# First feed-forward of a two-block transformer kernel: order of the chunk-end work on ScalarE and VectorE, and the places of two low halves

**Trace summary.** How to read it: one execution, slowest core, us unless ns; L and a number is a source line. 1 busy time by engine, 2 the same in 40 slices (tenths; PEclk the granted TensorE clock), 3 DMA queues, 4 the chain that set the end, 5 groups by cost and what they waited for, 6 DMA issues and landing times.

```text
span 2004.8 us, 24000 instructions
## 1 busy us (share of the span) xinstructions
PE 1964.1 (98%) x9572; PEld 1617.0 (81%) x9572; DVE 1318.2 (66%) x1817; ACT 938.7 (47%) x1293; POOL 110.1 (5%) x120
## 2 busy tenths in 40 slices
PE   8999999999999999999999999999999999999998
PEld 7887788878888878888788687888888878888876
DVE  6857647566544868787868978743444466858676
ACT  5637633456324545454542635542323353544555
POOL 0004300221000000000010300000000000000000
PEclk9999999999999999999999999999999999999999
DMA  4320023211423241505043123223232325233122
GB/s 136 112 79 21 22 84 98 92 63 64 147 85 105 85 147 43 168 22 168 22 147 99 49 79 101 85 84 104 85 105 88 102 105 168 63 105 127 42 99 81
DMA packets 164509, 184.47 MB, mean 92 GB/s; under 512 B 6823, under 2 KB 125862, under 8 KB 164398
## 3 DMA queue, kind: packets, MB, share of 16 engines
q1 hardware_dynamic: 161070, 175.03, 27.3%
q10 hardware_dynamic: 2624, 5.78, 0.9%
q0 software_dynamic: 704, 2.13, 0.4%
HBM read 180.81 MB, written 2.12 MB: 91 GB/s over the span
## 4 chain that ended last, share of the span: by engine, by line
PE 89%; DVE 6%; ACT 2%; issue 2%; DMA 0%; POOL 0%; DVEq 0%; SPq 0%; ACTq 0%; POOLq 0%
PE ps L570 27%; PE ps L571 27%; PE ps L572 27%; PE ps L694 2%; PE ps L729 1%; DVE WL L2275 1%; PE ps L710 1%; PE ps L766 1%; DVE X L2986 1%; PE ps L955 1%; ACT WH L1617 1%; ACT HH L1690 0%; DVE slots_r L2275 0%; DVE arena_r L3268 0%; DMA W<-in_w_in_dram 0%
## 5 line engine op out<-in xcount | busy, mean ns | idle before, releaser
L570 PE MATMUL ps<-HH,WH 128*128 128x512 f32 (+1 forms) x1464 | 560.0, 382 | 7.5 <-ACT arena L2158 3.9
L571 PE MATMUL ps<-HL,WH 128*128 128x512 f32 (+1 forms) x1464 | 556.6, 380 | 0.0
L2275 DVE TENSOR_TENSOR WL<-W,WH 128x2048 fp32r<-128x2048 f32 (+2 forms) x142 | 321.5, 2265 | 295.2 <-ACT WH L1617 294.6
L572 PE MATMUL ps<-HH,WL 128*128 128x512 f32 (+1 forms) x1336 | 507.0, 379 | 0.0
L1617 ACT ACTIVATE WH<-W 128x2048 fp32r<-128x2048 f32 (+2 forms) x143 | 268.5, 1879 | 178.1 <-DMA W<-in_ffn_w_up_dram 50.1
L570 PEld LDWEIGHTS ps<-HH,WH 128*128 128x128 f32 x1464 | 276.0, 189 | 62.2 <-issue 6.2
L571 PEld LDWEIGHTS ps<-HL,WH 128*128 128x128 f32 x1464 | 275.9, 188 | 51.8 <-issue 0.2
L572 PEld LDWEIGHTS ps<-HH,WL 128*128 128x128 f32 x1336 | 251.6, 188 | 47.4
L570 PE MATMUL ps<-WH,arena_r 128*128 128x512 f32 (+1 forms) x562 | 218.9, 390 | 10.6 <-DVE WL L2275 6.8
L572 PE MATMUL ps<-WH,arena_r 128*128 128x512 f32 (+1 forms) x562 | 218.1, 388 | 0.0
L570 PE MATMUL ps<-WH,HH 128*128 128x512 f32 x352 | 139.5, 396 | 1.6 <-DVE HL L2418 1.5
(11 more groups left out here) (410 smaller groups left out, 2743.2 us busy)
## 6 DMA issues: line engine op xcount, KB each, us to landing
W<-in_w_in_dram SPq DMA_DIRECT2D x50, 1024.0 KB, 5.2
W<-in_ffn_w_up_dram SPq DMA_DIRECT2D x44, 512.0 KB, 5.2
arena<-in_w_ff_dram SPq DMA_DIRECT2D x18, 1024.0 KB, 5.4
W<-in_w_gate_dram SPq DMA_DIRECT2D x16, 1024.0 KB, 5.1
W<-in_w_ff_dram SPq DMA_DIRECT2D x14, 1024.0 KB, 5.4
arena<-in_ffn_w_down_dram SPq DMA_DIRECT2D x12, 768.0 KB, 8.9
W<-in_w_out_dram SPq DMA_DIRECT2D x8, 1024.0 KB, 5.0
W<-in_w_branch_dram SPq DMA_DIRECT2D x8, 1024.0 KB, 5.0
```

Of the source, the lines that this page charges most:

```text
L570: pe.matmul(out_, st[0], mv[0], start=first, stop=False, skip_group_check=chained)
L571: pe.matmul(out_, st[0], mv[1], start=False, stop=False, skip_group_check=chained)
L572: return pe.matmul(out_, st[1], mv[0], start=False, stop=last, skip_group_check=chained)
L2275: dve.tensor_tensor(low[:, 0:n], raw[:, 0:n], plain(WH[:, j % RING, 0:n]), ALU.subtract).then_inc(slab_lo, 1)
```

**Old kernel.**

| | us |
|---|---|
| median of 3 runs | 2009.44 (2006.47 to 2009.63) |
| the profiled execution: its time, its span | 2006.47, 2004.8 |
| PE busy | 1964.1 (98%) |
| PE weight load busy | 1617.0 (81%) |
| DVE busy | 1318.2 (66%) |
| ACT busy | 938.7 (47%) |
| PE waited in the chunk ends of this stage (690 to 1006 us) | 6.3 in four waits, and 2.1 in one, each put down to a low half's DVE line |

**Computes.**

```python
def causal_dwconv(x, w, b):
    # depthwise, here 3 taps along the positions
    ...
def conv_ffn(h, w_up, conv_w, conv_b, w_down):
    a = causal_dwconv(h @ w_up, conv_w, conv_b)
    gate, val = jnp.split(a, 2, axis=-1)
    return (jax.nn.silu(gate) * val) @ w_down
...
        x = x + conv_ffn(rms_norm(x, norm_ffn_g[l]), ffn_w_up[l], ffn_conv_w[l], ffn_conv_b[l],
                         ffn_w_down[l])
```

**Modification.** Three things are done, all in the down projection of this stage. The low halves of b21 (used by P2) and t2 (used by P6) exchange their slots of `WL`, and the waits before their writes with them. The raw load of the up slab p+7 waits for the release of slab p+3 (P6) where it waited for that of slab p+2 (P2). In every chunk but the last, the taps and the gating of tile i move ahead of `add_parts(c, 0)` and the split of slab p+3, on both engines, while the forms of tile i come behind that split. In the last chunk the forms of tile i move ahead of the split of slab p+2.

```diff
--- before.py
+++ after.py
@@ -519,7 +519,7 @@
         def part_low(c, source):
 
             if source in ("b21", "t2", "t3"):
-                return WL[:, (F1.first[c] - {"b21": 2, "t2": 1, "t3": 3}[source]) % RING, 0:F1_N]
+                return WL[:, (F1.first[c] - {"b21": 1, "t2": 2, "t3": 3}[source]) % RING, 0:F1_N]
             off = F1_BLOCKS[source] - RAW_SLOTS
             return slots_r[:, off:off + F1_N]
 
@@ -1442,7 +1442,7 @@
                 if i == RING:
                     parameters()
                 if i - 7 in F1.first:
-                    sp.wait_ge(*release[i - 5])
+                    sp.wait_ge(*release[i - 4])
                 elif i >= RING:
 
                     sp.wait_ge(*release[i - RING])
@@ -2014,7 +2014,7 @@
                 for i in range(FT):
                     n, p = slab_of[("up", i), 1], F1.first[c]
                     last = c == len(F1.pairs) - 1
-                    split(n + 2 if n < p - 1 else p + 1 if last else p + 3)
+                    split(n + 2 if n < p - 1 else p + 1 if last else p + 2)
                     tap(i, 0)
                     tap(i, 1)
                     act.wait_ge(acc_ready, n0 + 2 * i + 1)
@@ -2025,9 +2025,12 @@
                         split(p + 1)
                     if n == p - 1:
                         if last:
-                            split(p + 2)
-                        forms(i)
-                        for m in range(3, 9 if not last else 7):
+                            forms(i)
+                            split(p + 3)
+                        else:
+                            split(p + 3)
+                            forms(i)
+                        for m in range(4, 9 if not last else 7):
                             split(p + m)
                         c += 1
 
@@ -2282,11 +2285,11 @@
                 if source == "b11":
                     dve.wait_ge(F1.t2_made, c + 1)
                 if source == "b21":
-                    dve.wait_ge(*release[p - 2])
+                    dve.wait_ge(*release[p - 1])
                 if source == "b22":
                     dve.wait_ge(F1.t1_made, c + 1)
                 if source == "t2":
-                    dve.wait_ge(*release[p - 1])
+                    dve.wait_ge(*release[p - 2])
                     dve.wait_ge(F1.t4_made, c + 1)
                 if source == "t3":
                     dve.wait_ge(slab_lo, p + 4)
@@ -3008,8 +3011,6 @@
                     if n == p - 1 and not last:
                         split(p + 2)
                         sum4(c)
-                        add_parts(c, 0)
-                        split(p + 3)
                     taps(i)
                     gated(i)
                     if n < p - 1:
@@ -3018,12 +3019,13 @@
                         split(p + 1)
                     if n == p - 1:
                         if last:
+                            forms(i)
                             split(p + 2)
-                        forms(i)
-                        if last:
                             sum4(c)
-                            add_parts(c, 0)
-                            split(p + 3)
+                        add_parts(c, 0)
+                        split(p + 3)
+                        if not last:
+                            forms(i)
                         for m in range(1, 7 if not last else 5):
                             add_parts(c, m)
                             split(p + m + 3 if not last else min(p + m + 3, p + 6))
```

**Predicted.** The prediction took TensorE to bound the stage, with waits only at chunk ends. Its terms, 3.7 + 1.7 + 1.7 + 1.9, gave about 9.0 us, so 2018.4 us; it predicted 2018 us, range 2012.5 to 2022.5.

**Outcome.** The kernel now needs 0.67% more time.

The changed kernel takes 2022.26 us (median of 4 runs, 2021.02 to 2023.21) against 2009.1 us (4 runs, 2006.47 to 2009.63), a ratio of 1.0067 with a 95% interval of 1.005 to 1.0086: slower by some 13 us. The prediction had 9.0 us. The profiled executions lie further apart than the medians do: that of the kernel before is the fastest of its four (2006.47), that of the changed kernel the slowest of its four (2023.21).

What follows compares the result with a forecast made beforehand.

Steps and rivals of the forecast that it cites:

- TensorE bounds the stage: Whole stage: TensorE waits only at the chunk ends, so any lengthened wait goes to the kernel's end in full.
- The last chunk: Before P5: forms now stand ahead of P2's split on both engines, so P5 starts some 3.7 us later.
- Chunks 1 and 2: Before P4: slab p+7's load waits for P6 instead of P2, delaying VectorE's add of P7; 1.7 us later in each.
- Chunk 0: Shorter parts, P6's low half late behind taps and gating, and the late load again: about 1.9 us.
- The moved order of the first three chunks: Taps and gating moved ahead: hides no wait of P6, as none stood there in chunk 1; no gain counted.
- the sum: All four chunk ends added: 3.7 + 1.7 + 1.7 + 1.9, about 9.0 us, so 2018.4 us.
- The rival named: Slab p+7 lands in time, later parts regain the last chunk's late start: 2010.5 us; within 0.2% given 0.13.

**Why the prediction missed the size, and what the change cost.**

The cause. The change slows the kernel by some 13 us (2009.1 to 2022.26, ratio 1.0067) because TensorE stands still longer at all four ends of the down projection's chunks, and then runs for some microseconds at half its clock. In the profiled executions the stage (from ScalarE's first form copy to its table load for the next norm) grew by 15.20 us: 8.55 of waits (8.33 to 16.88), and the remaining 6.65 nearly all clock. Filling the waits with matmuls that nobody reads, which ends no wait sooner, took 7.70 us off the stage and 5.6 off the median. The 7.70 are a little more than 6.65, since the profiled execution of the kernel before had itself lost some 1.4 us in the same way in chunk 0. On the medians the clock's part is smaller: 13.2 less 8.55 leaves about 4.6 us, if the waits are alike in every execution, as those that recur in other profiles are (4.73 and 4.75, 2.70 and 2.71, 5.36 twice). The fillers' 5.6 agree with that, if what the kernel before loses there is about 1 us on the median.

That TensorE bounds the stage, so that a wait goes to the end in full: right. With the last chunk's order alone put back, the time fell by 6.0 us and the stage by 6.00; nothing hid it.

The last chunk, where part P5 was forecast to start 3.7 us later: right as a wait. Forms ahead of the split of P2's slab mean that VectorE's low half waits for ScalarE's two form copies (1.76) and its high half (1.47) before it begins; the wait before P5 went from 1.73 to 5.36 us, 3.63 longer. As a cost it was too small: the 13 matmuls behind it took 5.68 us in place of 2.95. This chunk cost 6.3 us, not 3.7.

Chunks 1 and 2, forecast 1.7 us each: right as waits (0.90 to 2.42, and 0.91 to 2.70), and for the reason given. The load of the up slab behind the parts (slab p+7) has to wait for P6, since the low half of t2 now lies in that slot's memory; its split began at 821.52 us, behind the DMA, and VectorE's add of P7, for which P4 waits, stands behind the split. With the slots and the load's wait put back the waits were 0.90 again, while the new order was kept. As costs these chunks were 2.9 and 3.4 us.

Chunk 0, forecast 1.9 us for P6's late low half and the late load: its two waits rose from 4.79 to 6.40 us, 1.6 more, and the chunk cost about 2.6. The size is near, but only one of the two causes made it: the late load took the wait before P4 from 2.73 to 4.73 us, 2.0 more. P6's late low half did make TensorE wait 1.67 us, but a wait of 2.06 before P3 went in exchange, so the order gave back 0.4.

The moved order of the first three chunks, forecast to hide no wait of P6: right in its effect. With it alone the kernel took 2008.25 us, ratio 0.9996 (0.9987 to 1.0005).

The step that failed is the sum. It took each term as wait alone: 9.0 us against 8.55 measured, and priced a wait at its own length. The missing term, what the clock gives away behind a wait, measured 6.65 us net in the profiled executions and about 4.6 on the medians. The profile before had its sign: behind the 2.73 us wait of chunk 0 the granted clock was 0.84 and then 0.73 in two windows of 4 us. The forecast lengthened every such wait and never read that column. So 2018 us fell short by about 4, and the growth of 13.2 us lies just past the upper edge of the range, which was 2022.5 us or 13.06 above the 2009.44 it was reckoned from. The rival named, a late load that lands in time and a wait regained by later parts, did not happen in either half: the load landed as late as reckoned (5.6 us behind the end of P6 in chunk 1, 815.91 to 821.52, where 5.7 was reckoned), and no later wait in the last chunk grew shorter, as none stood there.

The Trainium skill (TensorE: Matmul & The Clock Gate, Part 1) says that "the default state is throttled, and activity releases the throttle", with 1.2 and 2.4 GHz as the two states. The trace agrees: the matmuls start 0.427 us apart where the windows show 0.50 and 0.227 apart where they show 1.00. The Trainium skill on the same page (TensorE: Matmul & The Clock Gate, Terms) prices the low state at its time times one less the share of the clock that is passed; an estimate from it for the last chunk is 5.68 times one half, 2.8 us, where the starts show 2.7.

What stays open: why the clock fell behind one wait and not behind another of the same length (below), and why behind the same wait of 5.36 us the slow matmuls ended after 13 starts in the changed kernel and after 10 with the slots and the load's wait put back (2.7 and 2.0 us lost). It makes the single profiled costs of chunks 0 to 2 uncertain by about 1.5 us each and that of the last by 0.7; the medians are the better measure of the whole.

**What to carry to other kernels.**

Where TensorE bounds, a wait of some microseconds can cost more than its length: read the granted clock behind the waits that are already there, and when a change lengthens them add the slow stretch (here 1.4 to 2.7 us for each wait that had one) to the sum. A slot exchange between two rings that share memory moves a load's release; ask which add or split stands behind that load's split in program order. And here the last pair's forms went ahead of the split of a slab although the parts that start next take that pair last, which cost 3.63 us of wait; whether the same order pays where the next parts take the pair first, no run tried.

**What the runs showed of the hardware.**

The lower clock followed every wait of 4.73 us or more in this stage (4.73 and 5.36 in the changed kernel, 4.75 with the last chunk's order back, 5.36 with the slots back), and also a wait of 3.90 us near 1620 us, in a later stage, that all six kernels have, before and after. In the changed kernel it reads:

```profile
1631.22 0.47 PE L570 MATMUL ps<-HH,WH 128*128 128x512 f32 x1 [3.90 <-ACT arena L2161]
```

Waits of 2.4 to 2.8 us were followed by it in some executions and not in others: it fell behind 2.42 and 2.70 in the changed kernel, behind 2.49 and 2.71 with the last chunk's order back and behind 2.73 in the kernel before, but stayed full behind 2.73 and 2.77 in two of the variants. Waits of 2.06 us and less never brought it down here. Matmuls whose results nobody reads hold the clock as well as real ones do: 59 of them held it at 1.00 over all four chunk ends.

The scatter of one kernel goes with the clock: of 21 executions of the kernel before, the three with a granted clock of 0.995 took 2011.03 to 2011.69 us, and all others, at 0.996 or 0.997, 2006.59 to 2010.21.

At the very start of the execution the column of the granted clock does not show the lower level: in the changed kernel matmuls of 256 columns start 0.213 us apart from 13.9 to 16.9 us, half the 0.427 of 512 columns at the lower level, and 0.12 apart from 17.3 us on, while the windows show 1.00 for both.
